# Gated linear attention with the state's path ahead of the levels, an early mean in four layer norms, and transfers that add the low halves of ten weight units

## The diff under test

Three things are changed.

- Layer norms `ln0` to `ln3`: in the middle of the units before the norm, TensorE sums `zsum` over the first four blocks (`near_sum`), and VectorE takes twice that early mean off the blocks (`near_shift`), so that squares and their sums are formed as the blocks come. After the last block the remaining mean's square is taken off the sum of squares by a small matmul against a row of -1; the centering is done beside it. In the last unit of `ao` and `go` the two halves have a bank each. The first unit after a norm takes the products with `xh` ahead of those with `xl`. The second half of each MLP's down projection is no loop any more, and `norm` has two filler matmuls in the place of four.
- GLA: the diagonal level is computed first, then the decayed keys and their transposes (between units of `gv`), the chunk states after level 2, the carried states and their products with the queries ahead of level 4; what is left after the last level is the product of the attention with the values. Units of `gr` stand at levels 1, 4 and 5, the last one behind the levels. `log_sigmoid` is done in two halves.
- For the units of `s` and `gate0` ScalarE writes -`raw` to `wlo`, and a transfer that GpSimd starts adds the unit from DRAM to it; VectorE does nothing for them.

```diff
-GLA_FILL = {1: ("gr", 0), 3: ("gr", 1)}
+GLA_FILL = {1: ("gr", 0), 4: ("gr", 1), 5: ("gr", 2)}
+DMA_LOWS = [U0[name] + i for name in ("s", "gate0") for i in range(COUNT[name])]
...
 # SyncE
-                if u >= RING:
+                if u - RING in DMA_LOWS:
+                    sp.wait_ge(hi_ready, u - RING + 1)
+                elif u >= RING:
                     low_ready(sp, u - RING)
 # GpSimd
+            for n, u in enumerate(DMA_LOWS):
+                pool.wait_ge(negated, n + 1)
+                pool.dma_start(wlo[u % RING][:], units_d[u], accum_op=ALU.add).then_inc(added_lo[u % RING], 16)
 # ScalarE, high_part
+                if u in DMA_LOWS:
+                    f(wlo[u % RING][:], raw[u % RING][:], ACT.Copy, scale=-1.0).then_inc(negated, 1)
                 f(whi[u % RING][:], raw[u % RING][:], ACT.Copy).then_inc(hi_ready, 1)
 # VectorE, low_part
-                if u < NU:
+                if u < NU and u not in DMA_LOWS:
...
 # TensorE, unit_first
-                for c in range(4):
-                    have(event, c + 1)
-                    ... three products of the chunk
+                with_high(0)
+                for c in range(1, 4):
+                    with_high(c)
+                    with_low(c - 1)
+                with_low(3).then_inc(job_done, 1)
+            def near_sum(ln):
+                pe.wait_ge(z_summed, SUMMED[ln] + 4)
+                mm(bank(JOB[ln + "_shift", 0])[:, 0, :], ones, zsum[:], start=True, stop=True).then_inc(job_done, 1)
 # TensorE, norm
                 square_sum(name)
-                keep_warm(4)
+                keep_warm(2)
 # TensorE, layer_norm, after the mean
-                norm(name)
+                pe.wait_ge(near_added, ADDED[name] + 5)
+                o = bank(JOB[name + "_sq", 0])
+                token_sum(o, 0, squares_of[0][:, 0, :], True, False)
+                keep_warm(1)
+                pe.wait_ge(shift_squared, LN[name] + 1)
+                flat = o[:].rearrange("p a s -> p (a s)")
+                for t in range(2):
+                    last = mm(flat[:, t * P:t * P + 8], shsq[:, t * P:(t + 1) * P], const("neg")[0:1, :], start=False, stop=t == 1)
+                last.then_inc(job_done, 1)
+                keep_warm(2)
+                spread(name)
+                keep_warm(8)
 # VectorE, layer_norm
-                center(name, z, D)
-                inverse(name)
-                link(v.memset(zsum[:], 0.0))
-                is_centered(name)
+                dve.wait_ge(shift_squared, LN[name] + 1)
+                for c in range(4):
+                    ins = v.scalar_tensor_tensor(out=two(z, c), in0=over(p[:, 0, :]), scalar=-1.0 / D, in1=two(z, c), op0=ALU.mult, op1=ALU.add)
+                    if c == 3:
+                        read_out(ins, j)
+                    elif c == 1:
+                        inverse(name)
+                    elif c == 2:
+                        link(ins)
+            def near_shift(ln, src, alpha):
+                for n, c in enumerate((2, 3, 0, 1)):
+                    v.scalar_tensor_tensor(out=two(z, c), in0=over(p[:, 0, :]), scalar=-2.0 / D / (alpha if c >= 2 else 1.0), ...)
+                read_out(v.scalar_tensor_tensor(out=zsum[:], in0=p[:, 0, :], scalar=-8.0 / D, in1=zsum[:], op0=ALU.mult, op1=ALU.add), j)
 # TensorE, GLA
-            for i in range(4):
-                unit_tok(U0["gv"] + i, JOB["gv", i])
-            for l in range(7):
-                if l in GLA_FILL: ... unit_up
-                level(l)
-            unit_up(U0["gr"] + 2, JOB["gr", 2])
-            ... transposes of the keys, filler, states, products with values and states
+            level(6)
+            for i in range(4):
+                if i == 3:
+                    ... transposes of the keys
+                unit_tok(U0["gv"] + i, JOB["gv", i])
+            for l in range(6):
+                if l in GLA_FILL: ... unit_up
+                if l == 4:
+                    across_chunks()
+                level(l)
+                if l == 2:
+                    states()
+            in_chunks()
             unit_up(U0["gr"] + 3, JOB["gr", 3])
 # VectorE, GLA, in the loop over six levels
+                if l == 0:
+                    for i in range(2):
+                        v.tensor_tensor(lg[i][:], two(gqT, i), two(b_exp, i), ALU.mult).then_inc(q_decayed, 1)
+                if l == 3:
+                    carry(1)
+                    carry(2)
```

More of the change, by code:

```diff
@@ L98, in plan @@
         add("scores", p, banks=2)
-    units("ao", 4); norm("ln0", True)
+    narrow_units("ao", "ln0")
     for layer in range(2):
         for half in range(2):
-            units(f"up{layer}{half}", 8); units(f"dn{layer}{half}", 8)
+            units(f"up{layer}{half}", 8)
+            if half == 0:
+                units(f"dn{layer}0", 8)
+        for i in range(8):
+            if i == 4:
+                add(f"ln{2 * layer + 1}_shift")
+            add(f"dn{layer}1", i, f"dn{layer}1")
         norm(f"ln{2 * layer + 1}", True)
@@ L183, in shape_constants @@
     put("one", np.ones((P, 1)))
+    put("neg", -np.ones((P, 8)))
     return c
@@ L282, in build @@
         lo_ready, pool_lo_ready = sem("lo_ready"), sem("pool_lo_ready")
+        negated, added_lo = sem("negated"), [sem(f"added_lo{i}") for i in range(RING)]
         job_done = sem("job_done")
@@ L341, in low_ready @@
                 eng.wait_ge(pool_lo_ready, u - POOL_LOWS[0] + 1)
+            elif u in DMA_LOWS:
+                eng.wait_ge(added_lo[u % RING], 16 * len([d for d in DMA_LOWS if d <= u and d % RING == u % RING]))
             else:
-                eng.wait_ge(lo_ready, per(u + 1 - (len(POOL_LOWS) if u > POOL_LOWS[0] else 0), g, RING))
+                eng.wait_ge(lo_ready, per(u + 1 - len([d for d in [*POOL_LOWS, *DMA_LOWS] if d < u]), g, RING))
         def evacuated(eng, j, g=None):
@@ L491, in unit_first, with unit_narrow, narrow_units, unit_down @@
                         for k in (2 * c, 2 * c + 1):
-                            last = three(o[:, m, :], tile(u, m * DB + k), (xh[:, k, :], xl[:, k, :]), m == k == 0, m == 1 and k == DB - 1)
-                last.then_inc(job_done, 1)
-            def unit_down(u, j, first, g=None):
+                            last = mm(o[:, m, :], tile(u, m * DB + k)[0], xl[:, k, :], start=False, stop=m == 1 and k == DB - 1)
+                    return last
+                with_high(0)
[6 more added lines that the diff above has]
+                mm(bank(JOB[ln + "_shift", 0])[:, 0, :], ones, zsum[:], start=True, stop=True).then_inc(job_done, 1)
+            def unit_narrow(u, j, ln=None, two_jobs=False):
+                arrived(u)
+                for m in range(2):
+                    if m == 0 or two_jobs:
+                        o = bank(j + m)
+                    for k in range(DB):
+                        last = three(o[:, 0 if two_jobs else m, :], tile(u, m * DB + k), (xh[:, k, :], xl[:, k, :]), k == 0, k == DB - 1)
+                    if m or two_jobs:
+                        last.then_inc(job_done, 1)
+                    elif ln:
+                        near_sum(ln)
+            def narrow_units(name, ln, event):
+                unit_first(U0[name], JOB[name, 0], event)
+                unit_narrow(U0[name] + 1, JOB[name, 1])
+                unit_narrow(U0[name] + 2, JOB[name, 2], ln)
+                unit_narrow(U0[name] + 3, JOB[name, 3], two_jobs=True)
+            def unit_down(u, j, first, g=None, ln=None):
                 arrived(u, g)
@@ L499, in unit_down @@
                 for k in range(UT):
+                    if ln and k == UT // 2:
+                        near_sum(ln)
                     if first is not None and k % 2 == 0:
@@ L782, in mlp @@
                                 unit_up(U0[up] + i, JOB[up, i], g)
-                    with pe.Fori(0, 2) as g:
-                        for i in range(RING):
-                            unit_down(U0[dn] + i, JOB[dn, i], None if i else 8 * (2 * layer + half), g)
+                    if half == 0:
+                        with pe.Fori(0, 2) as g:
+                            for i in range(RING):
+                                unit_down(U0[dn] + i, JOB[dn, i], None if i else 16 * layer, g)
+                    else:
+                        for i in range(8):
+                            unit_down(U0[dn] + i, JOB[dn, i], None if i else 16 * layer + 8, ln=f"ln{2 * layer + 1}" if i == 4 else None)
                 layer_norm(f"ln{2 * layer + 1}")
@@ L850, in _, with states @@
-            for t in range(2):
-                for i in range(2):
[L852 to L856, removed]
+            def states():
+                for t in range(2):
+                    evacuated(pe, JOB["kd", t])
+                for i in range(4):
+                    evacuated(pe, JOB["gv", i])
+                for c in range(3):
+                    t, r = c // 2, slice(64 * (c % 2), 64 * (c % 2) + 64)
+                    for i in range(2):
```

(112 more changed lines are left out.)

275 lines of the change are left out of this document (145 added, 130 removed).

## The program it belongs to

```python
def layer_norm(x, g, b):
    mu = jnp.mean(xf, axis=-1, keepdims=True)
    var = jnp.mean(jnp.square(xf - mu), axis=-1, keepdims=True)
    return ((xf - mu) * lax.rsqrt(var + LN_EPS) * g + b)

def gla_mixer(x, w_in, w_a2, b_a, g_norm, w_o):        # 4 heads, chunks of 64 tokens
    q, k, v, r, a_low = jnp.split(x @ w_in, B_SPLITS, axis=-1)
    log_a = jax.nn.log_sigmoid(a_low @ w_a2 + b_a) / 16
    def step(state, inp):                              # one chunk
        qi, ki, vi, gi = inp
        b = jnp.cumsum(gi, axis=2)
        b_last = b[:, :, -1:, :]
        diff = jnp.where(mask, b[:, :, :, None, :] - b[:, :, None, :, :], -jnp.inf)
        attn = jnp.einsum('bhid,bhjd,bhijd->bhij', qi, ki, jnp.exp(diff))
        intra = jnp.einsum('bhij,bhje->bhie', attn, vi)
        inter = jnp.einsum('bhid,bhde->bhie', qi * jnp.exp(b), state)
        new_state = jnp.exp(b_last) * state + einsum(ki * jnp.exp(b_last - b), vi)
        return new_state, intra + inter
    ...
    return (rms_norm(o) * g_norm * jax.nn.silu(r)) @ w_o

for i in range(2):
    mix = (dsa_mixer, gla_mixer)[i](h)
    h = layer_norm(DN_ALPHA * h + mix, ...)                                  # ln0, ln2
    h = layer_norm(DN_ALPHA * h + jnp.square(relu(h @ w_up)) @ w_down, ...)  # ln1, ln3
```

## Where the time went without the edit

| | |
|---|---|
| time, median of 3 runs | 1319.93 us (1314.97 to 1322.89) |
| profiled execution: its own time, its span | 1317.69 us, 1315.9 us |
| granted TensorE clock, mean | 0.992 of full speed |
| TensorE matmuls busy | 1264.1 us (96%) |
| VectorE busy | 888.4 us (68%) |
| ScalarE busy | 642.6 us (49%) |
| GpSimd busy | 46.4 us (4%) |
| DMA | 198.41 MB, mean 151 GB/s |
| chain that ended last | PE 78%, DVE 12%, ACT 4% of the span |

### One profiled run, no edit

The page is one execution under the profiler, slowest core; times in us unless marked ns, Lnnn a source line. Parts: engine busy times, 40 slices in busy tenths (PEclk is TensorE's granted clock), DMA queues, the critical chain, the costliest instruction groups (busy, mean ns, idle before and its releaser), DMA issues.

```text
span 1315.9 us, 25095 instructions
## 1 busy us (share of the span) xinstructions
PE 1264.1 (96%) x10634; PEld 1226.1 (93%) x10634; DVE 888.4 (68%) x1374; ACT 642.6 (49%) x834; POOL 46.4 (4%) x40
## 2 busy tenths in 40 slices
PE   8989999999996999999999999999999999999997
PEld 8868999999986999999999999899898989999997
DVE  6875764565668577546655459899776655899843
ACT  5464453442453335535435444464454455777631
POOL 0562000000000000000000000000000000000000
PEclk9999999999998999999999999999999999999999
DMA  9232255555331133545532553335445241454430
GB/s 359 94 116 97 97 192 194 190 192 190 118 138 71 65 129 129 208 180 188 192 128 95 206 185 129 126 138 186 158 167 190 97 158 65 160 192 178 173 129 33
DMA packets 28505, 198.41 MB, mean 151 GB/s; under 512 B 3440, under 2 KB 3952, under 8 KB 4736
## 3 DMA queue, kind: packets, MB, share of 16 engines
q1 hardware_dynamic: 27792, 195.83, 41.1%
q10 hardware_dynamic: 624, 1.31, 0.3%
HBM read 196.08 MB, written 1.05 MB: 150 GB/s over the span
## 4 chain that ended last, share of the span: by engine, by line
PE 78%; DVE 12%; ACT 4%; issue 2%; DMA 2%; POOL 2%; DVEq 0%; ACTq 0%
PE lin L464 23%; PE lin L466 22%; PE lin L465 22%; DVE wlo L1473 3%; PE lin L546 3%; PE att L539 2%; DVE conv L1952 2%; ACT whi L1031 2%; DMA raw<-units_dram 2%; PE lin L569 1%; POOL pr L449 1%; DVE qk L1814 1%; DVE z L1564 0%; POOL lg L449 0%; DVE h L1570 0%
## 5 line engine op out<-in xcount | busy, mean ns | idle before, releaser
L464 PE MATMUL lin<-xh,whi 128*128 128x256 f32 x1936 | 548.3, 283 | 4.2 <-DVE xl L1527 2.1
L1473 DVE TENSOR_TENSOR wlo<-raw,whi 128x2048 fp32r<-128x2048 f32 x179 | 409.6, 2291 | 206.2 <-ACT whi L1031 205.4
L465 PE MATMUL lin<-xl,whi 128*128 128x256 f32 x1936 | 541.2, 280 | 0.0
L466 PE MATMUL lin<-xh,wlo 128*128 128x256 f32 x1936 | 541.1, 279 | 0.0
L1031 ACT ACTIVATE whi<-raw 128x2048 fp32r<-128x2048 f32 x183 | 348.8, 1908 | 178.1 <-PE lin L466 164.9
L464 PEld LDWEIGHTS lin<-xh,whi 128*128 128x128 f32 x1936 | 365.0, 189 | 9.1 <-issue 5.6
L466 PEld LDWEIGHTS lin<-xh,wlo 128*128 128x128 f32 x1936 | 365.0, 189 | 0.0
L465 PEld LDWEIGHTS lin<-xl,whi 128*128 128x128 f32 x1936 | 364.4, 188 | 0.6 <-issue 0.5
L464 PE MATMUL lin<-fh,whi 128*128 128x256 f32 x512 | 143.4, 280 | 0.0
L465 PE MATMUL lin<-fl,whi 128*128 128x256 f32 x512 | 142.8, 279 | 0.0
L466 PE MATMUL lin<-fh,wlo 128*128 128x256 f32 x512 | 142.8, 279 | 0.0
(11 more groups left out here) (336 smaller groups left out, 1596.6 us busy)
## 6 DMA issues: line engine op xcount, KB each, us to landing
raw<-units_dram SPq DMA_DIRECT2D x183, 1024.0 KB, 4.8
h<-x_dram SPq DMA_DIRECT2D x1, 1024.0 KB, 7.0
memT<-mem_dram ACTq DMA_DIRECT2D x1, 1024.0 KB, 4.8
out_dram<-h SPq DMA_DIRECT2D x4, 256.0 KB, 2.0
consts<-consts_dram SPq DMA_DIRECT2D x1, 864.0 KB, 15.5
narrow_a<-narrow_a_dram SPq DMA_DIRECT2D x1, 544.0 KB, 8.8
vec<-vectors_dram SPq DMA_DIRECT2D x1, 245.5 KB, 17.6
posi<-pos_dram SPq DMA_DIRECT2D x1, 128.0 KB, 8.7
```

Source lines behind the costliest of these rows:

```text
L464: mm(out, w[0], a[0], start=first, stop=False)
L465: mm(out, w[0], a[1], start=False, stop=False)
L466: return mm(out, w[1], a[0], start=False, stop=last)
L1473: v.tensor_tensor(wlo[u % RING][:], raw[u % RING][:], whi[u % RING][:].bitcast(f32), ALU.subtract).then_inc(lo_ready, 1)
```

## On the chip

The kernel needs nearly the same time, 0.42% less.

| | before | after |
|---|---|---|
| time, median of 20 runs each | 1316.62 us (1309.24 to 1322.98) | 1311.24 us (1307.18 to 1316.66) |
| ratio of the runs, 95% interval | | 0.9958 (0.9941 to 0.9975) |
| profiled execution: its own time, its span | 1317.69 us, 1315.9 us | 1316.66 us, 1314.5 us |
| mean granted TensorE clock, over runs | 0.989 (25 runs) | 0.985 (20 runs) |
| TensorE matmuls busy, share of the span | 96% | 96% |

The kernel became 0.42% faster, 5.4 us by the medians, where 27 us had been added up and 1295 us forecast. The forecast had started from 1319.93 us, the median of three runs; over 20 runs the kernel before took 1316.62 us.

A forecast was written before the change was run, and what follows sets the result against it. The prediction took TensorE to set the time almost everywhere, with gains where it starves. It summed 13 + 11 + 2 + 1 = 27 us off 1319.93, near 1293, and said 1295 us, with 1281 to 1311, since gains partly become other waits.

The forecast's parts named there:

- 13 us from four norms: Layer norms ln0 to ln3: scaling 2.9 us earlier, 0.89 us of `xl` saved, 15 us for four, less 2 us early sums.
- Net 11 us in GLA: GLA: work moved into TensorE's holes, about 20 us less behind the levels, against 8 to 9 us more VectorE work among them.
- 2 us from the added transfers: Units of c and s: ten added transfers take 2.2 us each off VectorE, but TensorE idles only 2.25 us there.
- The danger named: Added transfers land late: ten units wait some 5 us each, 50 us lost, giving 1345 us; slower had chance 0.05.
- 1 us from fewer fillers in the other norms: Norms other than the four layer norms: fewer filler matmuls on TensorE give 1 us.

## Looking back

### Why the prediction was wrong

The direction was right and the size was not: 27 us were added up, 1295 us forecast with 1281 to 1311, and 1311.24 us measured, 5.4 us below the kernel before. A gain of over 0.5% had been given a chance of 0.87; the 0.42% measured had 0.08. The steps that failed are the two large terms of the sum: 11 us for GLA, which gave nothing that can be told from noise, and the 3.8 us for each of the norms ln0 and ln2, which gave 0.2 and 1.8 us in the trace.

**The main cause**, in two parts. The larger: of the 27 us some 15 did not come even when TensorE was kept busy in its waits. Some 10 of them are missing in the traces where VectorE's own chain makes the holes of TensorE: GLA, with fillers, is 4.7 us shorter than before where 11 were forecast, and ln0 and ln2 1.6 and 1.8 us where 3.8 each were. The change put more into that chain, and the waits moved and did not close. The smaller: TensorE stood idle where the change opened waits or dropped filler matmuls, whose result nobody reads (a layer norm had 26 and has 16), and then its clock fell to half (1.2 GHz in the place of 2.4), which took back some 4 us by the estimate below. Over 20 runs the mean granted clock was 0.985, against 0.989 before. With fillers put into the waits, and no other difference, the same kernel ran with a clock of 0.992 and a ratio to before of 0.9909 (0.9880 to 0.9939), against 0.9958 (0.9941 to 0.9975) without them: 12 us gained and not 5.4, and still not 27. (That clock is above the one of the kernel before. In proportion to the clocks, an estimate, some 4 of the 6.6 us were lost to the change, and the rest had been lost before.) The prediction had priced every stretch at the clock of the kernel before, and fewer fillers as a gain of 1 us. The Trainium skill, page "TensorE: Matmul & The Clock Gate", section "Part 1: The HAM clock gate", says that the lower of the two clocks is the default and that activity lifts it. The traces agree: in GLA TensorE was busy 2.27 of 6.30 us and then ran 9.40 us at a clock of 0.50; with fillers in that wait the work behind it ran at 1.00. Not every wait costs the clock: in one execution of the kernel after, ln0 and ln2 each had the same wait of 2.44 us, and the granted clock was 0.69 over ln0 and 1.00 over ln2.

**"13 us from four norms."** The steps were: one scaling 2.9 us earlier, `xl` off the path, 3.8 us for each norm. For the norm behind the first MLP this held (10.96 us before from the last unit to the next, 7.16 after), and the pair of norms behind the second MLP went from 18.74 to 14.88 us. Behind the first MLP the scaling did come 2.9 us earlier, counted from the last unit. The step failed for ln0 and ln2, the norms behind the two projections, where the sum counted only what leaves the path. VectorE gets the shift of eight blocks (2.8 us) and the added squares (1.8 us) around a low half (2.29 us) just ahead of the last blocks. So TensorE waited 2.44 us for the sum over the blocks, where it had waited 0.59. In ln2 the way from that sum to the scaling was 2.76 us shorter, as forecast, but the sum started 1.85 us later. From the last unit to the next ln2 fell from 11.3 to 9.5 us, and ln0 from 11.3 to 11.1, with half clock on it. When that low half was put behind the norm, the wait fell to 0.7 us and 1.9 us came back as a wait in the MLP: VectorE is full there. With the norms alone changed the kernel measured 0.9990 of the time before (0.9971 to 1.0008), with a clock of 0.983; with fillers in their waits 0.9965 (0.9949 to 0.9982) and 0.988. So the norms are worth about 4.6 us at a clock like before, not 13, and without fillers about 1 us. The trace of the norms alone shows more than that and where it went: from the last unit ahead of ln0 to the product with `narrow_f` at the start of the third block it was 7.0 us shorter than before (565.7 in the place of 572.7), and from there to the end 5.7 us longer (609.1 in the place of 603.4), with half clock in stretches of the third block that ran at full clock in the trace of before.

**"Net 11 us in GLA."** The step was that the work behind the levels goes into the holes, 20 us less there against 8 to 9 us more for VectorE among the levels. The work did move, but less than forecast. The products of the last level, before and after:

```profile
422.01 3.68 PE lin L819 x64
```

```profile
436.31 1.10 PE lin L904 x32
```

From their end to the sums of squares it was 27.1 us before (425.7 to 452.8) and is 15.8 us after (437.4 to 453.2), 11.3 us less and not 20. And the levels end 11.7 us later, not 8 to 9, with TensorE's moved work, its waits and the lower clock in it. TensorE's work was nearly the same (756 and 778 recorded matmuls), and of its 13.0 us of idle time 10.4 us stayed: 4.3 us in a new wait for the decayed keys, since VectorE forms a low half ahead of the scans that must wait for ScalarE, 4.0 us for the products of level 2, which has no unit of `gr` ahead of it, and 1.6 us at the end. With GLA alone changed the kernel measured 0.9987 of the time before (0.9960 to 1.0015), which leaves out 11 us; with the keys made earlier (one low half moved behind the scans, one behind the keys) 0.9965 (0.9938 to 0.9993), where half of that wait came back at the levels, and with fillers in the two long waits 0.9975 (0.9952 to 0.9998). The sum had counted holes as if they would close, where VectorE's chain makes them.

**"2 us from the added transfers."** This held by the trace: TensorE's gap of 2.25 us in the 46 us of c and s is gone (46.00 us busy of 46.00), two gaps of 0.7 and 0.4 us came behind it, and the part with these units took 130.9 us in the place of 133.2. VectorE's busy time in the 46 us fell by 8 us. The transfers were not timed alone; the whole change less its two other parts leaves about 2 us (5.4 less 1.7 and 1.3), which with intervals of 2 us and more to either side shows little. The danger named, that they land late, did not come: they land after 13.2 us and nobody waits.

**"1 us from fewer fillers in the other norms."** The norm of the third block's start went from 7.5 to 7.3 us, 0.2 us for one of four such norms. In the norms of the first two blocks the dropped fillers are part of the loss above.

What stays open: half clock also shows in stretches of the third block that the change does not touch, in the traces of some kernels and not of others. The same work there took 4.5 us longer in the trace after (second line) than before (first line), almost as much as the whole gain:

```profile
944.50:1034.90 90.40, 85.81 (x725) 84.90 (x725) 59.74 (x69) 46.66 (x53) 0.00 (x0) 1.00 0.49 175
```

```profile
938.50:1033.40 94.90, 90.04 (x724) 89.49 (x724) 59.70 (x69) 46.53 (x53) 0.00 (x0) 0.95 0.47 167
```

With only GLA changed it took 90.9 us, and 90.6 with the keys made earlier as well; the other seven kernels with a change took 93.7 to 95.0 us, the fastest one among them (94.7). Since before has one trace, of an execution with a clock above its mean, no run here shows how much of that the change brings. And the fillers in GLA alone measured only 1.6 us by the ratios, less than expected of them.

### What to carry to other kernels

Before a wait or a filler of TensorE is moved, look in the windows at the granted clock behind each stretch in which it stands; a shorter path that leaves it idle can pay the gain back at half clock, and fillers of about the length of the wait gave 1.6 to 6.6 us here, by the ratios, of which only the largest is clear of the intervals. Idle time that a chain on another engine makes does not close when TensorE's work is put into it in another order: count what that other engine gets to do ahead of each point where TensorE waits. And when VectorE is full, a piece of work taken from in front of one wait comes back as the next.

### What the runs showed of the hardware

- A filler (a matmul of 128 x 128 in fp32) is two recorded instructions of 0.114 us: 30 fillers took 6.8 us, 18 took 4.1.
- A transfer that adds 1 MB to SBUF landed after 9.3 to 15.8 us, median 13.2, against 4.8 for a plain load of the same size.
- The same feed-forward loops of the third block, with no wait and a granted clock of 1.00 throughout, took 181.9 us in one execution and 186.8 us in another of a kernel with the same code there (below: the kernel with GLA alone changed, then the one with the decayed keys made earlier as well). That is the size of the whole gain measured here, so single executions could not be compared. Of the ten traces two have the shorter time (GLA alone, and GLA with 18 and 17 fillers) and eight the longer, among them the kernels before and after and the fastest one. No run shows what it comes from.

```profile
1117.20:1299.10 181.90, 181.90 (x1585) 181.69 (x1584) 139.24 (x198) 110.30 (x146) 0.00 (x0) 1.00 0.42 151
```

```profile
1118.20:1305.00 186.80, 186.78 (x1584) 186.57 (x1584) 139.38 (x198) 110.27 (x146) 0.00 (x0) 1.00 0.41 147
```
